# V rows of two picks summed by one set of 64 by 64 matmuls, in place of one 128 by 128 matmul for each pick

### What is the reference?

```python
def peer_ffn(h, peer_wq, peer_subkeys, peer_u, peer_v):
    def block_fn(hb):                                    # 128 tokens
        q = (hb @ peer_wq).reshape(B, Q_BLOCK, PEER_HEADS, 2, PEER_HALF)
        s = jnp.einsum('bqhpd,hpnd->bqhpn', q, peer_subkeys).astype(jnp.float32)
        vals, idx = lax.top_k(s, PEER_TOPK)
        ...
        top_s, pos = lax.top_k(combo, PEER_TOPK)
        expert = jnp.take_along_axis(ids, pos, axis=-1)
        g = jax.nn.softmax(top_s, axis=-1).astype(hb.dtype)
        u_sel = peer_u[expert]
        a = jax.nn.gelu(jnp.einsum('bqhkd,bqd->bqhk', u_sel, hb))
        v_sel = peer_v[expert]
        return jnp.einsum('bqhk,bqhkd->bqd', g * a, v_sel)
```

### Which lines change?

For two picks n and n+1 together, each half of 512 columns gets four matmuls of 64 rows by 64 columns of the diagonal: the two diagonal blocks of pick n add into `acc[0]` at the token halves' own place, those of pick n+1 into `acc[1]` with the lower and upper 64 tokens exchanged. The sum of a tile now takes all four accumulator banks, so they no longer alternate between tiles: the first pair of a tile waits until VectorE has taken out the tile before. `collect` copies the exchanged halves back and adds the other banks, and stands at the seventh pick of the next tile instead of after its third head. Query products move to score banks 2 and 3, and the scores keep banks 0 and 1, so they wait for one another sooner; ScalarE's copy of the later scores moves to the point where TensorE makes them. The last tile is collected and opened like the others, not multiplied with the gate straight out of PSUM.

```diff
@@ -162,6 +162,7 @@
         diag = st.sb("diag", [P, 4, P])
         banks = [st.ps(f"s{i}") for i in range(4)]
         acc = [[st.ps(f"acc{i}{j}") for j in range(2)] for i in range(2)]
+        upper, lower = slice(64, P), slice(0, 64)
         w_in, sk_in, multiplied, q_moved = [st.sem(f"wq_in{i}") for i in range(2)], st.sem("sk_in"), st.sem("multiplied"), st.sem("q_moved")
         scored, moved = st.sem("scored"), st.sem("scores_moved")
         shifted, exped, used, done = st.sem("shifted"), st.sem("exponentials"), st.sem("scores_used"), st.sem("chain")
@@ -208,7 +209,7 @@
                         pe.wait_ge(w_in[m % 2], 16 * (m // 2 + 1))
                         if m >= 2:
                             pe.wait_ge(q_moved, m - 1)
-                    mm = nc.tensor.matmul(acc[1][m % 2][:, :], w_raw[:, m % 2, k, :], h2T[:, k, :], start=(k == 0),
+                    mm = nc.tensor.matmul(banks[2 + m % 2][:, :], w_raw[:, m % 2, k, :], h2T[:, k, :], start=(k == 0),
                                           stop=(k == KD - 1))
                     if k == KD - 1:
                         mm.then_inc(multiplied, 1)
@@ -217,29 +218,36 @@
                     pe.wait_ge(q_moved, 2 * h + 2)
                     if h == 0:
                         pe.wait_ge(sk_in, 16)
-                    if h >= 4:
-                        pe.wait_ge(moved, h - 3)
+                    if h >= 2:
+                        pe.wait_ge(moved, h - 1)
                     for j in range(2):
-                        mm = nc.tensor.matmul(banks[h % 4][:, tile(j)], pqT[:, 2 * h + j, tile(0)], skT[:, 2 * h + j, :],
+                        mm = nc.tensor.matmul(banks[h % 2][:, tile(j)], pqT[:, 2 * h + j, tile(0)], skT[:, 2 * h + j, :],
                                               start=True, stop=True)
                     mm.then_inc(scored, 1)
 
                 def later_scores(t):
                     for b in range(4):
-                        pe.wait_ge(moved, b + 5 if t == 1 else PH + 4 * (t - 2) + b + 1)
+                        pe.wait_ge(moved, PH + 4 * (t - 1) + b - 1)
                         for j in range(4):
-                            mm = nc.tensor.matmul(banks[b][:, tile(j)], pqT[:, 4 * b + j, tile(t)],
+                            mm = nc.tensor.matmul(banks[b % 2][:, tile(j)], pqT[:, 4 * b + j, tile(t)],
                                                   skT[:, 4 * b + j, :], start=True, stop=True)
                         mm.then_inc(scored, 1)
 
-                def add_row(n):
+                def add_pair(n):
                     t, m = place(n)
-                    pe.wait_ge(diagonal, n + 1)
-                    pe.wait_ge(uv_in[n % R], 16 * (n // R + 1))
+                    if m == 0 and t:
+                        pe.wait_ge(stored, 2 * t)
+                    pe.wait_ge(diagonal, n + 2)
+                    for i in range(2):
+                        pe.wait_ge(uv_in[(n + i) % R], 16 * ((n + i) // R + 1))
                     for j in range(2):
-                        mm = nc.tensor.matmul(acc[t % 2][j][:, :], diag[:, n % 4, :], uv[:, n % R, 1, j * BANK:(j + 1) * BANK],
-                                              start=(m == 0), stop=(m == E - 1))
-                    mm.then_inc(added, 1)
+                        side = slice(j * BANK, (j + 1) * BANK)
+                        for rows, other in ((lower, upper), (upper, lower)):
+                            nc.tensor.matmul(acc[0][j][rows, :], diag[rows, n % 4, rows], uv[rows, n % R, 1, side],
+                                             start=(m == 0), stop=(m == E - 2))
+                            mm = nc.tensor.matmul(acc[1][j][other, :], diag[rows, (n + 1) % 4, rows], uv[rows, (n + 1) % R, 1, side],
+                                                  start=(m == 0), stop=(m == E - 2))
+                    mm.then_inc(added, 2)
                 for m in range(AHEAD):
                     for k in range(KD):
                         product(m, k)
@@ -250,7 +258,8 @@
                     steps = [(m, k) for m in woven.get(h, ()) for k in range(KD)]
                     per = len(steps) // KD
                     for i in range(PT):
-                        add_row(h * PT + i)
+                        if i % 2 == 0:
+                            add_pair(h * PT + i)
                         for step in steps[i * per:(i + 1) * per]:
                             product(*step)
                     if h in scores_after:
@@ -258,10 +267,9 @@
                     if h == 5:
                         later_scores(1)
                 for t in range(1, NT):
-                    if t >= 2:
-                        pe.wait_ge(stored, 2 * (t - 1))
                     for n in range(t * E, (t + 1) * E):
-                        add_row(n)
+                        if n % 2 == 0:
+                            add_pair(n)
                         if n == t * E + E // 2 and t + 1 < NT:
                             later_scores(t + 1)
 
@@ -272,7 +280,7 @@
                         act.wait_ge(used, PH * (t - 1))
                     for b in range(4):
                         act.wait_ge(scored, PH + 4 * (t - 1) + b + 1)
-                        nc.scalar.activation(s[:, t % 2, 4 * b:4 * b + 4, :], banks[b][:, :]
+                        nc.scalar.activation(s[:, t % 2, 4 * b:4 * b + 4, :], banks[b % 2][:, :]
                                              .rearrange("p (j k) -> p j k", j=4), ACT.Copy).then_inc(moved, 1)
 
                 def exponentials(g):
@@ -296,11 +304,11 @@
 
                 def query_moved(m):
                     act.wait_ge(multiplied, m + 1)
-                    nc.scalar.activation(pqT[:, m, :], acc[1][m % 2][:, :], ACT.Copy).then_inc(q_moved, 1)
+                    nc.scalar.activation(pqT[:, m, :], banks[2 + m % 2][:, :], ACT.Copy).then_inc(q_moved, 1)
 
                 def first_scores(h):
                     act.wait_ge(scored, h + 1)
-                    nc.scalar.activation(s[:, 0, 2 * h:2 * h + 2, :], banks[h % 4][:, 0:2 * PK].rearrange("p (j k) -> p j k", j=2),
+                    nc.scalar.activation(s[:, 0, 2 * h:2 * h + 2, :], banks[h % 2][:, 0:2 * PK].rearrange("p (j k) -> p j k", j=2),
                                          ACT.Copy).then_inc(moved, 1)
                 for m in range(AHEAD):
                     query_moved(m)
@@ -315,6 +323,8 @@
                         q = g * (PT // FEW) + i
                         gelu(q)
                         diagonals(q)
+                        if h == 4 and i == 0 and 1 <= t < NT - 1:
+                            scores(t + 1)
                         if i == 2 and g + 1 < G:
                             exponentials(g + 1)
                         if i == 2 and g < PH:
@@ -324,8 +334,6 @@
                         first_scores(scores_after[g])
                     if g == 5:
                         scores(1)
-                    if h == 5 and 1 <= t < NT - 1:
-                        scores(t + 1)
 
             @block.vector
             def _(dve):
@@ -412,8 +420,13 @@
                 def collect(t):
                     dve.wait_ge(added, (t + 1) * E)
                     for j in range(2):
-                        nc.vector.tensor_copy(out[:, t, j * BANK:(j + 1) * BANK], acc[t % 2][j][:, :])\
-                          .then_inc(stored, 1)
+                        side = slice(j * BANK, (j + 1) * BANK)
+                        for rows, other in ((lower, upper), (upper, lower)):
+                            chain.step(nc.vector.tensor_copy(out[rows, t, side], acc[1][j][other, :]))
+                    chain.join()
+                    for j in range(2):
+                        side = slice(j * BANK, (j + 1) * BANK)
+                        nc.vector.tensor_tensor(out[:, t, side], out[:, t, side], acc[0][j][:, :], ALU.add).then_inc(stored, 1)
 
                 def opened(t):
                     chain(nc.vector.tensor_tensor(out[:, t, :], out[:, t, :], gate_row[:, :], ALU.mult))
@@ -433,25 +446,22 @@
                         dot(n)
                         if i == 1:
                             softmax(g)
+                        if h == 0 and t and i == 6:
+                            collect(t - 1)
                         if n >= FEW and i % FEW == 0:
                             weigh(n // FEW - 1)
                         for _ in range(3):
                             next(coming, None)
                     finish(coming)
-                    if h == 2 and t:
-                        collect(t - 1)
                     if t == NT - 1 and 3 <= h < 3 + NT - 1:
                         if h == 3:
                             dve.wait_ge(gate_in, 16)
                             dve.wait_ge(stored, 2 * (NT - 1))
                         finish(opened(h - 3))
                 weigh(N // FEW - 1)
-                dve.wait_ge(added, N)
-                for j in range(2):
-                    side = slice(j * BANK, (j + 1) * BANK)
```

(6 more changed lines are left out.)

### Where does the old version spend its time?

The page is one execution under the profiler, slowest core; times in us unless marked ns, Lnnn a source line. Parts: engine busy times, 40 slices in busy tenths (PEclk is TensorE's granted clock), DMA queues, the critical chain, the costliest instruction groups (busy, mean ns, idle before and its releaser), DMA issues. The chain is left out here.

```text
span 3762.4 us, 34538 instructions
## 1 busy us (share of the span) xinstructions
PE 3196.6 (85%) x11784; PEld 2049.4 (54%) x11784; DVE 2412.1 (64%) x4716; ACT 1396.4 (37%) x2332; POOL 704.7 (19%) x583
## 2 busy tenths in 40 slices
PE   8988778887787787778798988996799999598878
PEld 5655533333333333333376866875688888465556
DVE  4876427667767767767576446444788888644544
ACT  2334202222222222222243233333588888534443
POOL 0000014444444444444200000000122222000000
PEclk9998789999989989998998988998899999799988
DMA  8322149999999999999831210134799999521101
GB/s 273 112 87 76 35 167 383 410 389 422 421 413 419 418 412 417 418 412 413 328 89 55 79 34 12 57 88 159 268 367 377 371 371 371 185 62 45 29 29 56
DMA packets 346962, 896.17 MB, mean 238 GB/s; under 512 B 29601, under 2 KB 170401, under 8 KB 280610
## 3 DMA queue, kind: packets, MB, share of 16 engines
q0 software_dynamic: 84000, 549.52, 35.7%
q1 hardware_dynamic: 262786, 344.41, 26.8%
HBM read 891.73 MB, written 27.27 MB: 244 GB/s over the span
## 5 line engine op out<-in xcount | busy, mean ns | idle before, releaser
L240 PE MATMUL peer_acc<-peer_uv,peer_diag 128*128 128x512 f32 x2048 | 1000.2, 644 | 252.7 <-ACT peer_diag L294 246.9
L240 PEld LDWEIGHTS peer_acc<-peer_uv,peer_diag 128*128 128x128 f32 x2048 | 411.4, 206 | 829.0 <-issue 492.8
L409 DVE CUSTOM_DVE_ANT_0 peer_uv<-peer_uv,firsts_h 128x1024 f32<-128x1024 f32 x512 | 627.9, 1227 | 362.9 <-DMA peer_uv<-in_peer_uv,peer_experts 361.2
L200 POOL DMA_INDIRECT peer_uv<-in_peer_uv,peer_experts x512 | 580.6, 1134 | 1265.2 <-PE peer_acc L240 729.0
L2980 DVE TENSOR_TENSOR slotted_low<-slotted_raw,slotted_high 128x2048 fp32r<-128x2048 f32 x192 | 434.1, 2288 | 66.0 <-ACT slotted_high L2929 65.8
L2929 ACT ACTIVATE slotted_high<-slotted_raw 128x2048 fp32r<-128x2048 f32 x192 | 365.6, 1920 | 63.5 <-PE slotted_h L2886 51.2
L294 ACT ACTIVATE peer_diag<-all_consts,peer_weights 128x128 f32<-128x128 f32 x512 | 165.3, 390 | 325.5 <-DVE peer_weights L402 305.7
L285 ACT ACTIVATE peer_act_in<-peer_act_in 128x4 f32<-128x4 f32 x128 | 26.3, 205 | 647.9 <-DVE peer_act_in L409 647.8
L2886 PE MATMUL slotted_h<-slotted_high,slotted_xT_high 128*128 128x512 f32 x512 | 205.1, 401 | 6.2 <-DVE slotted_low L2980 4.1
L2886 PE MATMUL slotted_h<-slotted_high,slotted_xT_low 128*128 128x512 f32 x512 | 201.9, 394 | 0.0
L2886 PE MATMUL slotted_h<-slotted_low,slotted_xT_high 128*128 128x512 f32 x512 | 201.3, 393 | 0.0
(11 more groups left out here) (746 smaller groups left out, 5730.4 us busy)
## 6 DMA issues: line engine op xcount, KB each, us to landing
slotted_raw<-in_moe_w SPq DMA_DIRECT2D x192, 1024.0 KB, 8.5
mixers_raw<-in_w_in SPq DMA_DIRECT2D x56, 512.0 KB, 3.7
firsts_ada_raw<-in_w_ada SPq DMA_DIRECT2D x64, 256.0 KB, 2.7
third_raw<-in_w_in SPq DMA_DIRECT2D x30, 512.0 KB, 3.6
firsts_raw<-in_w_in SPq DMA_DIRECT2D x28, 512.0 KB, 4.0
firsts_ada_first<-in_w_ada SPq DMA_DIRECT2D x8, 1024.0 KB, 13.4
ffn_w_raw<-in_peer_wq SPq DMA_DIRECT2D x16, 512.0 KB, 4.1
peer_uv<-in_peer_uv,peer_experts POOLq DMA_INDIRECT x512, 11.3
```

The lines of the kernel that those rows point to most:

```text
L200: pool.indirect_dma_start(uv[:, n % R, :, :].rearrange("p a d -> p (a d)"), None, A["peer_uv"], bass.IndirectOffsetOnAxis(ap=experts[:, si ...
L240: mm = nc.tensor.matmul(acc[t % 2][j][:, :], diag[:, n % 4, :], uv[:, n % R, 1, j * BANK:(j + 1) * BANK], start=(m == 0), stop=(m == E - 1))
L409: nc.vector.tensor_tensor_reduce(uv[:, n % R, 0, :], uv[:, n % R, 0, :], h2[:, t, :], 1.0, 0.0, ALU.mult, ALU.add, act_in[:, side, i:i + 1 ...
```

### How fast was the old version?

| | |
|---|---|
| time, median of three executions | 3770.26 us (3770.05 to 3770.81) |
| profiled execution, time | 3764.16 us |
| profiled execution, span | 3762.4 us |
| granted TensorE clock, mean share of full speed | 0.917 |
| PE busy over the span | 3196.6 us (85%) |
| DVE busy | 2412.1 us (64%) |
| ACT busy | 1396.4 us (37%) |
| POOL busy | 704.7 us (19%) |
| gathers of u and v rows (q0) | 549.52 MB in 84000 packets, 35.7% of the 16 DMA engines' span |

### What was predicted before the run?

Gathers were taken to set the pace of the stage from the second tile on. First tile -8, end +4, last adding -2 and borders +3 gave -3 us: 3766 us forecast, range 3748 to 3784 us.

### What happened to the run time?

New time over old: 1.0031, so close to no change.

The change made the kernel slower: 3779.26 us (median of 13 executions, 3770.12 to 3783.32) after 3769.3 us (13 executions, 3757.19 to 3771.43), a ratio of 1.0031 with a 95% interval of 1.0021 to 1.0040. By the ratio that is 11.7 us more (the two medians differ by 10.0 us, the two means by 11.6 us), where 3 us less was forecast. The execution with the profile took 3783.08 us, its span is 3781.3 us, and the mean granted clock is 0.858 where it was 0.917.

What follows compares the result with a forecast made beforehand.

Steps and rivals of the forecast that it cites:

- The step that failed: At three tile borders TensorE waits some 8 us for the collection; ten slots hide most, leaving 1 us each.
- Gathers bound the stage: From the second tile on, DMA gathers at about 2.5 us a pick set the pace; faster TensorE moves none forward.
- Overlap of the blocks: In TensorE's adding, quarter-array blocks overlap at least in part, so adding takes between half and all of its present time.
- the strongest case for slower: Quarter blocks do not overlap: 3.6 us a pick, 560 us more, about 4330 us; slower in all had chance 0.18.
- The first tile: Query products crowd TensorE in the first tile; faster adding gains 20 us at most, counted as 8 us.
- The end: After the last pick, collecting takes about 6.3 us after 2.5 us, 4 us more; faster last adding gives perhaps 2 back.

### Why was the prediction wrong?

**The main cause.** The kernel became 11.7 us slower (by the ratio of 1.0031) because TensorE waits at three tile borders for the finished tile to be collected. Packing two picks takes all four accumulator banks, so the next tile's sum cannot start beside them. The collection stands behind the seventh dot product of the next tile and ends at 908.3 us, while the first diagonals of that tile start at 899.1 us. In that time no gather slot is released: GpSimd waits 12.5 us, and the DMA engines, which set the pace from the second tile on (419 GB/s before), move 25 GB/s for 6 us. The 16 picks behind each border take 47.1 to 47.6 us in place of 39.8 to 40.7. With the wait added to the kernel before, and its full matmuls kept, those 16 picks took 46.6 to 47.3 us and the kernel 0.53% longer; with the same collection work at the same place and no such wait it took as long as before (a ratio of 0.9999, 0.9989 to 1.0009); the packed kernel with the collection three picks earlier, where it ends before the first new diagonals, took as long as before too (1.0000, 0.9990 to 1.0009).

**The step that failed.** The prediction put the wait at "some 8 us", trusted that "the ten slots should hide most of it", and counted 1 us for each border. The delay against the first diagonals is 9.2 us, so its size was about right; its cost was not. The picks from two ahead of a border to 32 behind it took 6.8 to 8.3 us longer, or 22.7 us for three, where the sum had 3. Some 6 us of these also come with the moved collection work alone, and come back elsewhere; the wait by itself, put into the kernel with full matmuls, cost 16.9 us, or 5.6 us a border. The ten slots were not free to hide it. The page of before could have shown that: GpSimd waits 729.0 us for TensorE's additions there, so slots are short all the time, and a gather lands a median of 11.3 us after its issue, 4 to 5 picks of about 2.5 us. Its timeline has a wait of 5.3 us even at the same border, where no collection held TensorE up:

```profile
L200 POOL DMA_INDIRECT peer_uv<-in_peer_uv,peer_experts x512 | 580.6, 1134 | 1265.2 <-PE peer_acc L240 729.0
...
peer_uv<-in_peer_uv,peer_experts POOLq DMA_INDIRECT x512, 11.3
```

```profile
892.81 1.74 POOL L200 DMA_INDIRECT peer_uv<-in_peer_uv,peer_experts  x1 [5.32 <-PE peer_acc L240]
```

At the first border of after, the gathers still in flight fed the DMA engines for 9 us after the last issue, from 898.9 to about 908 us; the next issue came at 912.35 us. So some 4 us of new delay (9 less 5.3) could be hidden, not 9.2. That is an estimate from these rows, and the other runs fit it: where the collection put diagonals off by about 4 us and TensorE did not wait, GpSimd waited 8.2 and 9.75 us, and the DMA engines lost 1.6 and 1.0 us at the first border, against 6.5 us here.

The forecast time is off by a little from its own sum: 3 us below the 3770.26 us of before is 3767 us, not 3766 us.

**Gathers bound the stage.** This part was right. TensorE's adding fell from 1000.2 to 699 us busy, and the picks away from the borders hardly moved: outside the first tile and the border stretches they took 6.9 us less, but the two kernels with full matmuls and a moved collection took 6.2 and 5.0 us less there as well, so that is not the packing's; 4.4 us of the 6.9 lie in the 32 picks that follow, from which the collection was moved away.

**Overlap of the blocks.** The forecast for adding was between half and all of its present time, and the strongest case for slower was that quarter blocks would run one after the other and cost 560 us. They ran fully side by side: eight waves of 0.43 us for four picks, half of the 7.13 us before. The Trainium skill, in TensorEngine Tiling (Array Packing), Key Properties, says that tiles operate independently and can load weights and multiply in parallel; the trace agrees, with four matmuls, and four weight loads, that start within 0.02 us. The kernel was slower for another reason.

**The first tile.** Query products crowd TensorE there, and a faster adding was counted at 8 us; by the first 126 dot products it gave 4.6 us (367.7 to 363.1 us), and 5.0 us in the packed kernel with the earlier collection. The two kernels with full matmuls, which are as before in this part, took 365.3 and 366.7 us, so the packing's own share lies between 2 and 5 us.

**The end.** The last tile's collection was counted at 4 us for its additional operations less 2 us for faster adding; it measured 1.0 us from the last dot product to the end of the stage (12.9 after 11.9 us). The kernels with full matmuls, whose end is as before, took 12.7 and 12.5 us, so even this is not clear of scatter, and no run shows the two terms apart. Half copies cost as much as whole banks, as foreseen: 0.69 us against 0.68 us each.

**The clock.** It was not in the forecast, and it is not what sets the loss off. The mean granted clock fell from 0.917 to 0.858, and in the stretch from 1100 us from 0.92 to 0.71, as TensorE pauses for longer between its batches; after a pause a wave takes 0.85 us and not 0.43. The kernel with the earlier collection has 0.864 and no loss, and the one with full matmuls and the wait has 0.914 and all of it. The Trainium skill, in TensorE: Matmul & The Clock Gate, Part 1, says that the default state is throttled and that activity releases it; the trace agrees (PEclk 0.50, the level of 1.2 GHz, in the 6 us behind the wait of 13 us, and 0.98, nearly all at 2.4 GHz, in the next 6). At the border the half clock makes the wait dearer: the first pair's four waves take 3.4 us there, and would take 1.7 us at full clock by the two wave times; the kernel with full matmuls and the wait begins its batch at half clock too. What a full clock would save in the packed kernel was not tried.

### What carries over to other kernels?

A faster engine that is not the bottleneck is worth little, and what is paid for it in buffers may come due on the bottleneck: here a sum that takes all four PSUM banks, in place of two of them in turn, made a collection that was free into a stop of the gathers. When a double buffer is given up, take the time from the first new operand to the end of the drain, add the wait that the ring has already (here 9.2 us and 5.3 us), and compare that with the work still in flight (here 9 us), not with the number of slots in the ring. Put the drain ahead of the first new operand: with the collection three picks earlier it ended at 894.7 us, the first new diagonals began at 897.3 us, and the loss was gone.

### What did the hardware show?

- Four float32 blocks of 64 by 64 ran side by side in every wave, though two blocks of different rows wrote the same PSUM bank at once (different partitions of it), and the smaller weights loaded faster: 129 ns at the shortest and 228 ns at the longest, where the full ones took 185 and 339 ns. The means, 187 and 206 ns, hide this, since more of the smaller loads ran at half clock.
- A copy of 64 partitions from PSUM that moved them to the other 64 took 689 ns, one that left them in place 687 ns, and a copy of all 128 partitions 678 ns: on VectorE the exchange was free, and half the height saved nothing.
- TensorE at half clock gave back what packing saves on a short batch. Behind the border, at a granted clock of 0.50, the next gather went out 4.0 us after the start of the first pair (908.35 to 912.35 us). In the kernel before, at 1.00, the gathers for the first two picks in the same place went out 2.3 and 4.0 us after the start of the batch (899.04 to 901.30 and 903.01 us).
